# Convolution and state mixer of a two-layer decoder trunk: rows of (4 tokens, 32 channels) replaced by rows of (8 tokens, 16 channels), with both ways through DRAM

## The chip, the cores and the metric

The kernel runs on all 8 cores of one Trainium2 chip. Each core computes one row of the batch (2048 tokens of 1024 channels) by itself. The metric is the device time of the slowest core in microseconds (us). The profile is of one execution, on the slowest core of it (core 5). Engines are named as in the profile: PE is the matmul engine, DVE the vector engine, ACT the scalar engine (evictions, tanh, gelu, silu), SP the engine that issues most DMAs, POOL the one that loads the weights.

## The reference

```python
for l in range(2):
    h = rms_norm(x, norm1[l])
    z = h @ w_in                                  # 512 | 1024 | 512 | 3 x 1024
    gates = sigmoid(z[..., 2048:] + b_gate)
    y_a = s5_mixer(z[..., :512]) @ ssm_w_proj     # 32 groups of 16 channels, 64 complex states each
    y_b = conv_module(z[..., 512:1536])           # GLU, causal depthwise conv of 31 taps, layer norm over 512, silu, @ w_proj
    y_c = pool_mixer(z[..., 1536:2048])           # causal means over 2, 4, 8, 16 tokens, grouped product, @ w_proj
    x = x + (gates[0] * y_a + gates[1] * y_b + gates[2] * y_c) @ w_out
    h = rms_norm(x, norm2[l])
    x = x + (silu(h @ w_gate) * (h @ w_up)) @ w_down
return rms_norm(x, final_norm)
```

The state mixer is a diagonal complex recurrence h[t] = a h[t-1] + B u[t], y = Re(C h) + D u, then gelu and a gate g * sigmoid(g @ w_glu + b). B and C are computed on the chip from the raw parameters.

## The kernel before

Everything is kept transposed, channels on the 128 partitions and tokens along the columns, in four blocks of 512 columns (block b holds the tokens t with t mod 4 = b). Products of the normed input H run as chains of 8 matmuls of 128x512 into one of 8 PSUM banks (`proj8`). The weights come in 512 KB pieces through a ring of six slots (`slot`, order in `slot_order`), issued by POOL.

Per layer, `layer(l)` first projects: `u_blk` the state mixer's input, `p_blk` the pooling's, `c_blk` the convolution's with its GLU. ACT or DVE evicts into a staging tile STG, and `spread` moves that by SBUF-to-SBUF DMAs into rows: UD and HC hold, on a partition, (token mod 4, channel mod 32), and along the columns the rest of tokens and channels; UC likewise for the pooling. On such rows a convolution over tokens is a matmul with a small constant matrix.

- **Convolution**, `conv_by(b)`: for block b and each of 4 banks 9 taps x 4 channel groups, matmuls of 128x32 column tiles, 512 wide: 576 a layer, whose weights are nine slots ("cd"). ACT evicts each bank into CV[b].
- **State mixer.** `gens` builds its matrices (`powers`/`in_mats`: W1 into the state; `out_mats`: WC out of it; `inside`: KM within a piece of 8 tokens); layer 0's run during its first projections, layer 1's in layer 0's FFN. `st1(pt)` (PE, banks 0 to 3) forms the input of a quarter (8 groups), `scan(pt)` (DVE, 128x1024 products with rotation tables and 128x256 scans) runs the recurrence and writes HPREV, `st2(pt)` (PE) adds KM and WC parts, and ACT applies gelu into G. `ssm()` yields scan by scan, and the layer's loop steps it between projections, so that DVE's scans lie under PE's projections. `glu(b)` multiplies by w_glu.
- **Layer norm** of the convolution by blocks: `ln_sum(b)` on DVE (sums over the four channel tiles, squares for b < 2; ACT squares for b = 2, 3), `ln_stat(b)` on PE with a matrix of ones over all partitions, `ln_rs`, `ln_apply` (two 128x2048 DVE operations), `ln_silu` (ACT) into YB.
- **Pooling**, `pool_edge`, `pool_sums(m)`: column tiles on UC, evicted by ACT into PO; three small DVE operations correct the first tokens. `fold_scale`/`fold` make the pooling's output weights WPR.
- **Merge**, `merge(j, b, ...)`: for output tile j and block b, for each of the three branches a gate projection (8 matmuls of H) and a branch product (4 matmuls of G, YB or PO).

Each engine works off its instructions in the order in which the Python code emits them and waits for semaphores where an operand or a buffer requires it; nothing reorders them. The order after the projections was, in `layer`: conv of blocks 0 and 1, st2(0), ln_sum(0), st2(1), ln_sum(1), pooling with ln_stat(0), ln_stat(1) in between, ln_apply(0), st2(2), st2(3), ln_apply(1), conv(2), glu(0), glu(1), conv(3), glu(2), glu(3), fold, ln_stat(2), ln_stat(3), ln_silu(0), ln_silu(1), merge(0, 0), ln_apply(2), ln_apply(3), merge(0, 1), ln_silu(2), ln_silu(3), and the rest of the merge. Since YB was made by blocks, merge(0, b) needs YB of block b alone:

```python
pairs = [(wb[:, 1536 + kt * 128:1664 + kt * 128], YB[:, kt, b * 512:(b + 1) * 512]) for kt in range(4)]
aft = S["yb"][b]
```

Most instructions come from helpers, whose lines the profile shows: L254 matmul, L243 ACT, L224 and L232 DVE with two or three operands, L261 one DMA, L270 several DMAs under one semaphore, L841 the scan.

## Time and profile before

| | |
|---|---|
| Median of 3 runs | 2069.91 us (2069.27 to 2070.36) |
| Profiled execution, slowest core | span 2067.5 us (cores 2063.7 to 2067.5) |
| PE busy | 1983.7 us (96%) |
| DVE busy | 1005.5 us (49%) |
| ACT busy | 675.9 us (33%) |
| POOL busy | 87.2 us (4%) |
| DMA | 156.31 MB, mean 76 GB/s |

The span is on the profiler's clock, from the first to the last instruction of the slowest core; the time of a run contains a little more. Layer 0's mixers run from about 50 to 530 us (projections to 190, convolution to 283 mixed with the rest, then merge), its output product and FFN to about 1072; layer 1 begins there and has its mixer tail at 1183 to 1277. Busy shares are means over stages that differ: what a stage is limited by is read from that stage. A wait for several semaphores is put down to the one that came last.

### The profile page before, as it was taken

To read this page: it belongs to the slowest core of one execution; us is meant where nothing else is said; L and a number is where in the kernel's file an instruction comes from. 1 tells how busy PE (TensorE), PEld (TensorE's weight loads), DVE (VectorE), ACT (ScalarE), POOL (GpSimd) and SP (SyncE) were. 2 spreads that over 40 slices of the span, in tenths; PEclk is the share of its full clock that TensorE was granted. 3 is DMA by queue.
4 is the path that set the end of the run, shared out by engine and by line. 5 is a ranking of instruction groups with operands and counts; after the bars stand their busy time and mean duration, and the time that the engine had idled before them with its cause. 6 is when DMAs were issued, how large, how long until landed. Compare 5 with 4: busy or idle time off the path is not lost.

```text
span 2067.5 us, 31143 instructions; the slowest of 8 cores (2063.7 to 2067.5 us)
## 1 busy us (share of the span) xinstructions
PE 1983.7 (96%) x11536; PEld 918.4 (44%) x11536; DVE 1005.5 (49%) x1480; ACT 675.9 (33%) x1122; POOL 87.2 (4%) x164
## 2 busy tenths in 40 slices
PE   3799899999999999999999989999999999999996
PEld 1344544444444444444444454444444444444443
DVE  6789654444454444433353885444446223233235
ACT  6633672222333203115242258322224110101123
POOL 1001000000000000000000000000000000000000
PEclk9899999999999999999999999999999999999998
DMA  9537242212422213135378645312252220413103
GB/s 238 123 67 141 51 102 41 41 21 41 143 52 52 62 23 70 26 67 99 86 199 163 140 86 79 81 23 41 39 145 42 41 41 1 72 31 51 31 11 163
DMA packets 57235, 156.31 MB, mean 76 GB/s; under 512 B 6016, under 2 KB 26880, under 8 KB 54528
## 3 DMA queue, kind: packets, MB, share of 16 engines
q0 software_dynamic: 22032, 79.14, 23.6%
q1 hardware_dynamic: 32176, 72.03, 11.7%
q10 hardware_dynamic: 2880, 3.15, 0.6%
q8 instruction: 96, 1.57, 0.3%
q14 instruction: 51, 0.42, 0.1%
HBM read 193.58 MB, written 25.17 MB: 106 GB/s over the span
## 4 chain that ended last, share of the span: by engine, by line
PE 92%; DVE 3%; ACT 3%; issue 2%; DMA 0%; DVEq 0%; ACTq 0%; POOLq 0%
PE ps L254 92%; ACT sq_s L243 1%; DVE h L232 0%; DVE gt L224 0%; ACT po L243 0%; DMA slot<-wts 0%; ACT ph L243 0%; DVE idx L228 0%; DVE cv L224 0%; ACT yb L243 0%; DVE x L232 0%; ACT rs_s L243 0%; ACT g L243 0%; DVE acce L232 0%; DVE kst L232 0%
## 5 line engine op out<-in xcount | busy, mean ns | idle before, releaser
L254 PE MATMUL ps<-h,slot 128*128 128x512 bf16 x5376 | 1203.9, 380 | 8.0 <-DVE h L232 6.6
L254 PEld LDWEIGHTS ps<-h,slot 128*128 128x128 bf16 x5376 | 525.8, 98 | 642.2 <-issue 18.3
L224 DVE TENSOR_TENSOR actb<-ps,sgf 128x512 bf16<-128x512 f32 x176 | 121.5, 692 | 419.2 <-PE ps L254 407.0
L254 PE MATMUL ps<-actb,slot 128*128 128x512 bf16 x1408 | 305.9, 379 | 0.0
L243 ACT ACTIVATE sgf<-ps 128x512 f32<-128x512 f32 x176 | 105.1, 597 | 594.2 <-PE ps L254 585.1
L232 DVE SCALAR_TENSOR_TENSOR acc<-gt,ps 128x512 f32<-128x512 f32 x180 | 123.5, 688 | 238.7 <-PE ps L254 233.8
L243 ACT ACTIVATE gt<-ps,hb 128x512 f32<-128x512 f32 x192 | 130.7, 686 | 330.7 <-PE ps L254 330.7
L254 PEld LDWEIGHTS ps<-actb,slot 128*128 128x128 bf16 x1408 | 137.6, 98 | 165.9 <-issue 0.2
L224 DVE TENSOR_TENSOR x<-ps,x 128x512 f32<-128x512 f32 x192 | 130.3, 690 | 134.9 <-PE ps L254 134.9
L261 POOL DMA_DIRECT2D slot<-wts x150 | 79.3, 532 | 1816.5 <-PE ps L254 1778.5
L254 PE MATMUL ps<-mg,slot 128*128 128x512 bf16 x512 | 115.0, 386 | 5.6 <-DVE mg L232 5.6
L243 ACT ACTIVATE sq_rb<-x 128x512 bf16<-128x512 f32 x128 | 77.4, 627 | 118.6 <-DVE x L232 62.9
L254 PE MATMUL ps<-g,slot 128*128 128x512 bf16 x384 | 94.0, 379 | 0.0
L232 DVE SCALAR_TENSOR_TENSOR h<-x,cols_s,rs_rb 128x512 bf16<-128x512 f32 x96 | 64.7, 746 | 45.2 <-ACT rs_rb L243 45.2
L254 PEld LDWEIGHTS ps<-mg,slot 128*128 128x128 bf16 x512 | 50.8, 99 | 68.8 <-issue 10.6
L254 PE MATMUL ps<-yb,slot 128*128 128x512 bf16 x256 | 65.7, 379 | 2.3 <-DVE acce L232 2.3
L254 PE MATMUL ps<-po,wpr 128*128 128x512 bf16 x256 | 65.7, 379 | 0.0
L254 PE MATMUL ps<-hc,slot 128*32 128x512 bf16 x1152 | 63.7, 379 | 0.0
L232 DVE SCALAR_TENSOR_TENSOR x<-ps,x 128x512 f32<-128x512 f32 x64 | 41.8, 685 | 35.2 <-PE ps L254 35.2
L254 PEld LDWEIGHTS ps<-g,slot 128*128 128x128 bf16 x384 | 37.3, 98 | 46.1 <-issue 1.7
L243 ACT ACTIVATE stg<-ps 128x512 bf16<-128x512 f32 x64 | 36.9, 594 | 50.1 <-PE ps L254 43.6
L243 ACT ACT_TABLE_LOAD x32 | 41.1, 1283 | 35.3 <-PE ps L254 29.3
(130 smaller groups left out, 1195.8 us busy)
## 6 DMA issues: line engine op xcount, KB each, us to landing
slot<-wts POOLq DMA_DIRECT2D x150, 512.0 KB, 6.7
x<-xT SPq DMA_DIRECT2D x16, 512.0 KB, 17.6
x<-xT SPq DMA_DIRECT2D x4, 2048.0 KB, 16.3
x_mid<-x SPq DMA_DIRECT2D x4, 2048.0 KB, 8.2
x<-x_mid SPq DMA_DIRECT2D x4, 2048.0 KB, 17.5
outT<-x SPq DMA_DIRECT2D x4, 2048.0 KB, 6.4
uc<-stg SPq DMA_DIRECT2D x64, 64.0 KB, 7.0
hc<-stg SPq DMA_DIRECT2D x32, 128.0 KB, 2.8
```

The lines of the kernel that those rows point to most:

```text
L224: return (eng or dve).put(lambda e: e.tensor_tensor(out=out, in0=a, in1=b, op=op), after)
L232: return dve.put(lambda e: e.scalar_tensor_tensor(out=out, in0=a, scalar=s, in1=b, op0=op0, op1=op1), after)
L243: return act.put(lambda e: e.activation(out=out, in_=a, func=func, **kw), after)
L254: ins = e.matmul(out, lhsT=a, rhs=b, start=start and i == 0, stop=stop and i == n - 1, **kw)
L261: eng.put(lambda e: e.dma_start(out=out, in_=in_), list(after) + [d.tok], tok)
```

## The change

The rows become (8 tokens, 16 channels): partition 16 t + c holds token mod 8 = t and channel mod 16 = c, for 32 groups of 16 channels, which are the state mixer's own groups. What it does, part by part:

- x is packed so that token mod 8 and the pair of halves fit the new rows. u and h go to their rows through DRAM: `stage` writes a block's staging tile (512 KB) to u_mid or h_mid, and `gather` reads it back with two DMAs on the rows.
- `conv_by(i)` works on a quarter of the groups: 5 taps per group, full 128x128 matmuls of 256 columns, 160 a layer; ten per bank, and two ACT evictions of 256 columns per bank into CV[i].
- `st1` is 16 matmuls into 64 columns each, in pairs. `st2(pt)` has 8 full KM matmuls and 16 of WC with 64 rows each, 256 (255) wide. It now runs inside the scan of the next quarter (step 5 of `scan(pt + 1)`), where only banks 4 to 7 are in the rotation; that of quarter 3 comes after the first pooling. HP, the state before each piece, has one buffer for all quarters.
- The gelu goes to GS and by `bring_back` to DRAM (eight DMAs of 16 partitions) and, when these have landed, by one read of 512 KB into a quarter of G.
- `inside()` makes KM's first rows with 32 small matmuls in one bank, after all four `out_mats`; one write to k_mid and 8 reads lay out KM. `out_mats` writes WC on DVE without ACT's copies, `powers` and `in_mats` have half the pieces.
- The layer norm is on these rows: the sum over channels is a sum over the 8 groups of CV[i] and over 16 partitions (EF, EB: block matrices) and over all four quarters, accumulated in two banks that are kept. `ln_apply(i)`, `ln_silu(i)` follow when all four are in; the silu goes to CSQ and by `bring_back` through y_mid into a quarter of YB. All four quarters are needed for any block of the merge: `aft = S["yb"]`.
- The convolution's weights are ten slots, and "glu" comes after them. pack, unpack and the constants follow the new rows.

The core of the diff:

```diff
         def conv_by(i):
+            S["cvt"][i] = tc = []
+            for k in range(4):
+                bk = bank()
...
+                        t = mm(ps[:, bk, 256 * e:256 * e + 256],
+                               [(w[:, (n % 16) * 128:(n % 16) * 128 + 128], HC[:, g, 4 - a:260 - a])], after,
+                               start=a == 0, stop=a == 4)
...
         def st2(pt):
+            bs = [bank() for _ in range(4)]
+            after = S["hprev"] + S["ud"] + out["k"]
+            for i in range(2):
+                for j in range(4):
+                    g = 8 * pt + 4 * i + j
+                    t = mm(ps[:, bs[j], 256 * i:256 * i + 256], [(KM[:, g], UD[:, g])], after + [bank_free[bs[j]]], stop=False)
+                    after = []
+                for ri in range(2):
+                    for j in range(4):
+                        g = 8 * pt + 4 * i + j
+                        r = slice(64 * (g % 2), 64 * (g % 2) + 64)
+                        t = mm(ps[:, bs[j], 256 * i + 1:256 * i + 256],
+                               [(WC[r, g // 2, ri, 1:9].rearrange("p a b -> p (a b)"), HP[r, g // 2 - 4 * pt, ri, 0:255])],
+                               [], tp=(64 * (g % 2), 0), start=False, stop=ri == 1)
...
+            tw, tr = bring_back(s_g, pt, GS, G[:, pt].rearrange("p b x -> p (b x)"), te, [], 0)
...
+        def stage(eng, mid, b, k, toks):
+            o = mid.rearrange("(m p) x -> p m x", p=128)[:, :, 512 * b:512 * b + 512]
+            t = dma(eng, o, STG[k][:, :], d_stg[k], toks)
...
+        def bring_back(mid, i, src, dst, after, dst_after, k):
+            rows = mid.rearrange("(g c) (t x) -> c g t x", c=16, t=8)
+            t = dmas(sp, [(rows[:, 8 * i:8 * i + 8, t], src[16 * t:16 * t + 16]) for t in range(8)], d_back[k], after)
+            return t, dma(sp, dst, mid[128 * i:128 * i + 128], d_back[k + 1], [t] + dst_after)
...
+        def ln_silu(i):
+            ys = CSQ[i % 2]
+            te = []
+            for r in range(8):
+                g = 8 * i + r
+                te.append(actv(ys[:, r], CV[i][:, r], AF.Silu, [S["ln"][i], S["lnc"]] + S["csq_free"][i % 2],
+                               bias=LNC[:, 2, g:g + 1], scale=LNC[:, 1, g:g + 1]))
+            S["silu"][i] = te[-1]
+            tw, tr = bring_back(s_y, i, ys, YB[:, i], te, S["tab_end"] + S["ls_free"][0] + S["ls_free"][1] + S["wgs"], 2)
...
-                    aft = S["yb"][b]
+                    aft = S["yb"]
...
         def ssm():
+                    if i == 5 and pt:
+                        st2(pt - 1)
...
         pool_edge()
         pool_sums(0)
+        st2(3)
+        for m in range(1, 4):
+            pool_sums(m)
+        for i in range(4):
+            ln_sum(i)
+            ln_stat(i)
+        fold_scale()
+        S["glu"] = slot(l, "glu", 0)
+        ln_apply(0)
+        glu(0)
+        ln_silu(0)
+        ln_apply(1)
...
+        ln_apply(3)
+        glu(3)
+        fold([slot(l, "wpc", h) for h in range(2)])
+        ln_silu(3)
...
         merge(0, 0, ws, True)
```

How the change moves instructions, at three places of layer 0. First DVE, at the end of the last scan (hprev or hp is what the scan writes, la, lt or ls the sums and csq the squares of the layer norm, edge and po the pooling's first tokens). Before:

```order
L224 TENSOR_TENSOR tmp<-tab_80,tmp 128x1024
L224 TENSOR_TENSOR hprev<-tmp 128x4x256 [waits s_dve]
L224 TENSOR_TENSOR la<-cv_68 128x1024 [waits s_dve,s_act]
L224 TENSOR_TENSOR lt_87<-la 128x512 [waits s_dve,d_stg6]
L224 TENSOR_TENSOR csq_91<-cv_68 128x2048
L224 TENSOR_TENSOR la<-cv_69 128x1024 [waits s_dve,s_act]
L224 TENSOR_TENSOR lt_88<-la 128x512 [waits s_dve]
L224 TENSOR_TENSOR csq_92<-cv_69 128x2048
L224 TENSOR_TENSOR edge<-edge,up 128x16 [waits s_act]
L224 TENSOR_TENSOR edge<-edge,cols_s 128x16 [waits s_dve]
```

Now, from the last of the four triples of edge operations on:

```order
L230 TENSOR_TENSOR edge<-edge,up 128x16 [waits s_act]
L230 TENSOR_TENSOR edge<-edge,cols_s 128x16 [waits s_dve]
L230 TENSOR_TENSOR po<-edge,up 128x8x2 [waits s_dve]
L230 TENSOR_TENSOR la<-cv_69 128x1024
L230 TENSOR_TENSOR ls_86<-la 128x512 [waits s_dve]
L230 TENSOR_TENSOR csq_96<-cv_69 128x2048
L230 TENSOR_TENSOR la<-cv_70 128x1024 [waits s_dve]
L230 TENSOR_TENSOR ls_87<-la 128x512 [waits s_dve]
L230 TENSOR_TENSOR csq_97<-cv_70 128x2048
L230 TENSOR_TENSOR la<-cv_71 128x1024 [waits s_dve]
```

The sums of the layer norm stood behind the scan; now they stand behind all four edge corrections, and the sums of all quarters follow one another.

Then PE, in the last projections before the convolution, around the fourth first-stage group (ud,w); s_act and s_dve are waits for ACT and DVE. Before:

```order
L254 MATMUL ps<-h,slot_56 128x512 [waits s_dve,d_slot2]
L254 MATMUL ps<-h,slot_56 128x512 x7
L254 MATMUL ps<-h,slot_56 128x512 [waits s_act]
L254 MATMUL ps<-h,slot_56 128x512 x7
L254 MATMUL ps<-ud,w_67 128x256 [waits s_dve]
L254 MATMUL ps<-ud,w_67 128x256 x15
L254 MATMUL ps<-h,slot_57 128x512 [waits s_dve,d_slot3]
L254 MATMUL ps<-h,slot_57 128x512 x7
```

Now:

```order
L260 MATMUL ps<-h,slot_57 128x512 [waits s_dve,d_slot2]
L260 MATMUL ps<-h,slot_57 128x512 x7
L260 MATMUL ps<-ud,km 128x256 [waits s_act]
L260 MATMUL ps<-ud,km 128x256 [waits s_dve]
L260 MATMUL ps<-ud,km 128x256 [waits s_act] x2
L260 MATMUL ps<-hp,wc 128x255 x8
L260 MATMUL ps<-ud,km 128x256 x4
L260 MATMUL ps<-hp,wc 128x255 x8
L260 MATMUL ps<-h,slot_57 128x512 [waits s_act]
L260 MATMUL ps<-h,slot_57 128x512 x7
L260 MATMUL ps<-ud,w_68 64x256 x16
```

A second stage (ud,km and hp,wc) of quarter 1 stands between two projections, and its first matmuls wait for the evictions of the banks.

Last PE, at the first step of the merge; slot,wgs are fold's matmuls, d_back3 is the arrival of YB from DRAM. Before:

```order
L254 MATMUL ps<-csq_92,onesh 128x512 [waits s_act]
L254 MATMUL ps<-csq_92,onesh 128x512 x3
L254 MATMUL ps<-h,slot_58 128x512 [waits s_act,d_slot4,d_slot5]
L254 MATMUL ps<-h,slot_58 128x512 x7
L254 MATMUL ps<-g,slot_59 128x512 [waits s_act]
L254 MATMUL ps<-g,slot_59 128x512 x3
L254 MATMUL ps<-h,slot_58 128x512 [waits s_act]
L254 MATMUL ps<-h,slot_58 128x512 x7
L254 MATMUL ps<-yb,slot_59 128x512 [waits s_act]
L254 MATMUL ps<-yb,slot_59 128x512 x3
```

Now:

```order
L260 MATMUL ps<-slot_59,wgs 128x512 [waits s_dve,s_act]
L260 MATMUL ps<-slot_59,wgs 128x512 [waits s_dve]
L260 MATMUL ps<-h,slot_60 128x512 [waits s_act,d_slot0,d_slot5]
L260 MATMUL ps<-h,slot_60 128x512 x7
L260 MATMUL ps<-g,slot_55 128x512 [waits s_act]
L260 MATMUL ps<-g,slot_55 128x512 x3
L260 MATMUL ps<-h,slot_60 128x512 [waits s_act]
L260 MATMUL ps<-h,slot_60 128x512 x7
L260 MATMUL ps<-yb,slot_55 128x512 [waits s_act,d_back3]
L260 MATMUL ps<-yb,slot_55 128x512 x3
```

The statistics (lt,onesf and csq,onesh) have gone from here to the front of the gates, and the first product of YB waits for a DMA, where it waited for ACT.

## Rows read from the trace of the kernel before

**Rows 1.** the page: busy us (share) xinstructions by engine; chain that ended last

```profile
PE 1983.7 (96%) x11536; PEld 918.4 (44%) x11536; DVE 1005.5 (49%) x1480; ACT 675.9 (33%) x1122; POOL 87.2 (4%) x164
...
PE 92%; DVE 3%; ACT 3%; issue 2%; DMA 0%; DVEq 0%; ACTq 0%; POOLq 0%
```

**Rows 2.** windows: us, busy (xcount) of PE PEld DVE ACT POOL, clock, DMA, GB/s

```profile
190.00:283.00 93.00, 85.51 (x1370) 45.32 (x1363) 59.47 (x73) 61.74 (x108) 6.88 (x13) 0.96 0.47 87
...
1072.00:1113.00 41.00, 41.00 (x196) 18.91 (x194) 5.39 (x8) 13.86 (x24) 2.94 (x7) 1.00 0.96 186
1183.00:1277.00 94.00, 87.45 (x1392) 47.38 (x1391) 65.84 (x80) 60.94 (x108) 6.87 (x13) 0.96 0.52 90
```

**Rows 3.** PE timeline, layer 0: start, us, operation xcount [idle <-releaser]

```profile
57.90 6.51 PE L254 MATMUL ps<-h,slot 128*128 128x512 bf16 x16 [3.31 <-DVE h L232]
...
100.86 3.15 PE L254 MATMUL ps<-ud,w 128*128 128x256 bf16 x16 [4.47 <-ACT stg L243]
...
122.06 1.92 PE L254 MATMUL ps<-ud,w 128*128 128x256 bf16 x16
123.81 27.79 PE L254 MATMUL ps<-h,slot 128*128 128x512 bf16 x128
...
189.56 15.78 PE L254 MATMUL ps<-hc,slot 128*32 128x512 bf16 x288
...
238.40 0.30 PE L254 MATMUL ps<-ud,km 128*32 128x256 bf16 x4
...
241.24 0.41 PE L254 MATMUL ps<-hprev,wc 128*32 128x255 bf16 x8
...
282.61 1.02 PE L254 MATMUL ps<-yb,slot 128*128 128x512 bf16 x4
```

**Rows 4.** PE timeline, layer 1: first stage and first YB matmul

```profile
1074.22 38.15 PE L254 MATMUL ps<-h,slot 128*128 128x512 bf16 x176
1112.20 1.91 PE L254 MATMUL ps<-ud,w 128*128 128x256 bf16 x16
...
1276.64 1.03 PE L254 MATMUL ps<-yb,slot 128*128 128x512 bf16 x4
```

**Rows 5.** PE timeline in layer 0's FFN: two groups of inside()

```profile
844.59 0.22 PE L254 MATMUL ps<-zero,fbt 128*32 128x32 bf16 x3
...
845.14 3.63 PE L254 MATMUL ps<-h,slot 128*128 128x512 bf16 x16
```

**Rows 6.** DVE timeline: tables, sums, apply, gating (layer 0), scan (layer 1)

```profile
104.11 0.76 DVE L224 TENSOR_TENSOR gt<-gt,gt 128x576 f32<-128x576 f32 x1
...
212.05 1.23 DVE L224 TENSOR_TENSOR la<-cv 128x1024 f32<-128x1024 f32 x1 [0.17 <-DVE hprev L224]
...
235.67 2.29 DVE L224 TENSOR_TENSOR cv<-cv,lt 128x2048 f32<-128x2048 f32 x1 [0.17 <-DVE cv L224]
...
253.23 2.48 DVE L232 SCALAR_TENSOR_TENSOR g<-ps,g 128x512 bf16<-128x512 f32 x4 [0.88 <-ACT ps L243]
...
1210.56 1.23 DVE L224 TENSOR_TENSOR hprev<-tmp 128x1024 bf16<-128x1024 f32 x1
```

**Rows 7.** ACT timeline, layer 0: table load, evictions of WPR, silu

```profile
208.86 1.28 ACT L243 ACT_TABLE_LOAD   x1 [2.72 <-PE ps L254]
...
273.07 4.03 ACT L243 ACTIVATE wpr<-ps 128x512 bf16<-128x512 f32 x8
...
279.54 5.75 ACT L243 ACTIVATE yb<-cv,cols_s 128x512 bf16<-128x512 f32 x8
```

**Rows 8.** DMA issues (KB each, us to landing), and the timeline of SP

```profile
hc<-stg SPq DMA_DIRECT2D x32, 128.0 KB, 2.8
...
km<-k_mid SPq DMA_DIRECT2D x4, 512.0 KB, 5.9
...
ud<-stg ACTq DMA_DIRECT2D x16, 128.0 KB, 11.5
...
71.81 2.49 SPq L270 DMA_DIRECT2D ud<-stg  x4
```

More of the change, by code:

```diff
@@ L286, in quad @@
     def quad():
-        k = min((k for k in (0, 4) if k in turn["from"]), key=lambda k: max(turn["at"][k:k + 4]))
+        k = min((k for k in (0, 4) if all(k + i in turn["from"] for i in range(4))), key=lambda k: max(turn["at"][k:k + 4]))
         turn["gen"] += 1
@@ L626, in gens @@
         yield from out_mats(3)
[L627 to L631 removed]
+        yield from inside()
         out["re"] = [free[0], free[1], free[2], out["kpe"], wc[3][-1]]
@@ L1220, in layer @@
                 step(sc, 1)
-        km_load(1)
-        while S["sums"] < 2:
-            step(sc)
-        for _ in conv_by(0):
-            step(sc, 2)
+        S["cv_free"] = cv_free
+        for i in range(3):
+            for _ in conv_by(i):
+                step(sc, 2)
         while S["sums"] < 4:
             step(sc)
-        for _ in conv_by(1):
+        for _ in conv_by(3):
             step(sc, 2)
```

536 lines of the change are left out of this document (247 added, 289 removed).

## The prediction

> **What bounds the kernel now.** I read the page's busy times and its chain of waits first, then the windows, then the timelines of PE, DVE, ACT and SP around the mixers. PE is busy 96% of the span and makes up 92% of the chain [rows 1]: time leaves when PE loses work and comes back when PE has to wait. So the question is not how much matmul work the change saves but how long PE stands still in its new order. The mixer tails are where PE has slack today: 7.5 us idle of 93 in layer 0 and 6.6 of 94 in layer 1 [rows 2]. There DVE and ACT are busy for about 60 of the 93 us, under PE's work. The profiled execution spans 2067.5 us; the runs' median, 2069.91, is 2.4 above it, and I add these 2.4 at the end. About 0.2% (4.1 us) is what a measurement can tell from no change.
>
> **What it removes from PE,** per layer:
> - Convolution: 576 column tiles at 15.78/288 = 0.055 us [rows 3] are 31.6 us; 160 full tiles of 256 columns at half of a 512-wide matmul's 27.79/128 = 0.217 [rows 3] are 17.4. **-14.2.**
> - First stage of the state mixer: 16 matmuls take 1.75 (122.06 to 123.81; 1.92 with their drain) [rows 3]; 16 half-width tiles, two side by side, would take 0.88, four times: **-3.5**. No row here has two tiles side by side along the output columns at 64; the 32-wide ones do run four abreast (0.055 against 0.217), which is why I take the pairing. If not: 0.
> - Second stage: each quarter takes 3.05 (238.40 to 241.45, its last 8 matmuls starting at 241.24) [rows 3]; now 8 full tiles and 16 of 64 rows, 256 wide. Paired 1.75, one after another 2.6. I take 2.0, four times: **-4** (bounds -5.2 and -1.8).
> - Tables: in layer 0's FFN, where PE has no gap, 16 groups of the state mixer's inner matrix (two of them in the 0.55 us from 844.59 to 845.14) [rows 5] become 32 small matmuls, and 64 transposes become 32: **-6** once (bounds -4 and -7). At layer 0's start PE waits 4.47 us in that stage [rows 3], and DVE ends its tables at 104.9 [rows 6]. Now DVE merges eight pairs of half-height operations and waits for no copies by ACT, so that it ends near 98; PE waits for all the tables at once, but then has only 32 small matmuls, 48 projections at 0.217 and two first-stage groups to do. With some waiting for DVE and for banks the second of these groups ends at an estimated 115.4, not 123.8: **-8.4** (bounds 0 and -13).
>
> The rows show PE going from full matmuls to 32-column tiles without a gap (the convolution starts at 189.56 with no idle time noted) [rows 3]. The Trainium skill, "TensorEngine Tiling (Array Packing)", Key Properties, says that a mode switch drains the array, which speaks against the second stage here, with its 16 row-tiled matmuls between full ones, twice a quarter; no run so far has row tiles. A drain is bounded by the difference of 1.92 and 1.75 us [rows 3], 0.17; four switches in each of four quarters would be 2.7 per layer.
>
> **What it adds.** *Second stage in the middle of the projections.* Quarters 0 to 2 may only use banks 4 to 7, the ones the projections use. PE waits before, for their evictions (two or three ACT passes of 0.50, 4.03/8 [rows 7], and one on DVE of 0.62 [rows 6]: 1 to 1.9), and behind: the next bank comes free only after a gelu table load of 1.28, a first eviction, and the way there (2.25). 3.6 a quarter, three quarters: **+10.8** per layer (bounds 6 and 18, the latter if DVE's eviction stands behind two scan operations of 1.23 [rows 6]).
>
> *The end of the convolution.* In layer 0, 288 projection matmuls at 0.217 (62.4) follow that group, then two more first-stage groups, the convolution and three state quarters: 115.4 + 62.4 + 1.8 + 17.4 + 6 + 10.8 = 213.8. In layer 1, from 1112.2 [rows 4], there are 304 (65.9) and four groups: 1112.2 + 65.9 + 3.5 + 17.4 + 6 + 10.8 = 1215.8. The scans of layer 1 end at 1211.8 [rows 6], just before, so DVE does not move it.
>
> *The tail, counted from there.* Before, the layer norm was taken a block at a time: two blocks' sums were ready before the pooling, and the last two blocks were applied inside the merge. Now statistics add up over all four quarters, and the first merge step needs all of YB. Step by step:
> 1. Pooling and the last state quarter: 20+28+44+76 = 168 column tiles (9.2 us), 2 for the state quarter, two waits of about 2 for ACT: 15. Four evictions at 0.50 and the edge operations: **18.4** (bounds 15 and 22). DVE has these edges in its queue ahead of the sums and cannot begin them earlier.
> 2. Sums on DVE: 1.23 and half of that for the sums, 2.29 for the square of a whole 128x2048 tile [rows 6], 4.2 with the gaps, for two quarters, and 1.9 for the two whose square is ACT's: 30.6. The last statistics matmuls, mean, variance, logarithm and exponential with two table loads of 1.28 [rows 7]: **37.2**.
> 3. DVE then applies and gates in turn: 4 x (2 x 2.29 + 2.48) [rows 6] = 28.2, to **65.4**. PE's 64 gate matmuls (14 us) lie beside this, and its last eight matmuls for the pooling's weights wait in banks that DVE's gates release.
> 4. ACT copies those (it has them ahead of the last silu) and makes the last silu quarter, 8 x 0.45 (half-size pieces of 0.72, 5.75/8 [rows 7], with their fixed part): **70**.
> 5. The last quarter goes to DRAM and back: SP issues eight pieces at 0.62 (2.49/4 [rows 8]), 5.0; they land 2.3 later (2.8 for the existing spreads of 128 KB [rows 8]); then a read of 512 KB that is issued after all eight landed. The nearest rows are the 5.9 median of km [rows 8] and less when the DMA engines are quieter; I take 4.2. **82** (bounds 78 and 90).
>
> So the first YB matmul, at 282.61 before [rows 3], comes at 213.8 + 82 = 295.8: **+13**. In layer 1 it is 1215.8 + 82 = 1297.8 against 1276.64 [rows 4]: **+21**. PE has work for about 39 of these 82 us (pooling 10, state quarter 2, statistics 5, gates 14, the rest 8, part of it at the lower clock); 43 are idle in each layer, against 7 today.
>
> [...]
>
> *The u path of layer 1* now goes to DRAM and back while the DMA engines are 96% busy (1072 to 1113) [rows 2]. The present spreads there take 11.5 us [rows 8]; a write and a gather in sequence take up to twice that, against a slack of about 17 us for the last block: 80 of the 176 matmuls ahead of the first stage [rows 4] come after it. **+4** (bounds 0 and 10).
>
> *The clock.* After 3.31 us of idling 16 matmuls took 6.51 us instead of 16 x 0.217 = 3.5 [rows 3], that is at 1.2 GHz instead of 2.4. Behind a stall of 43 us the merge pays this 3 once, and the statistics matmuls some 1: **+4** per layer (bounds 2 and 10).
>
> The convolution's evictions, twice as many at half the size, and the convolution's one more weight slot cost nothing: ACT is busy 33% [rows 1] and the slots are loaded ahead.
>
> **Sum:** 13 + 21 + 4 + 8 - 6 = +40 (savings ahead of the first YB matmul are already in the 13 and 21). 2067.5 + 40 + 2.4 = **2110 us**.
>
> **Rivals.**
> *A, the saving wins (the other side).* All that PE loses is 2 x 21.7 + 8.4 + 6 = 57.8 us. If the tail were hidden as today and only the middle waits cost their 21.6, the kernel would come to 2070 - 36 = 2034; with those hidden as well, 2012. The mechanism: DVE's and ACT's passes between the edges and the last silu run on the new rows in half the 51 us of steps 2 to 4, so that gates and pooling cover them. It decides where the 43 us of idle tail fall under about 21 per layer. Against it: the sums stand behind the edges in DVE's order, and the applies are the same 128x2048 operations as in [rows 6]. Chance 0.09.
> *B, the same,* within 4.1 us: the tail about 20 us shorter per layer. 0.03.
> *C, dearer trips.* The round trip takes 15 to 20 us, as a landing of 11.5 for one half [rows 8] would make it, or the u path takes all its 10: +9 to +20, 2119 to 2130. For it: eight strided pieces of 512 B rows. 0.18.
> *D, shorter tail,* with SP issuing faster than 0.62 and landings of 2 us, and the pooling's edges done by 15: -10 to -25, 2085 to 2100. 0.15.
> *E, no pairing of 64-row or 64-column tiles, or drains between modes:* 1.8 x 2 + 3.5 x 2, or 2.7 x 2, on the sum: 2115 to 2121. 0.08.
> The forecast itself (2100 to 2119): 0.47.
>
> **Range.** 2085 to 2133 takes in C, D and E and the bounds of the tail. Faster 0.09, same 0.03, slower 0.88.
>
> **What would show it.** In the changed profile: PE idle time of 30 us or more between the last convolution matmul and the first YB matmul in each layer, ended by a DMA (YB from its DRAM copy); waits of 3 to 4 us around each of the three middle state quarters, with an ACT table load in them; the convolution at 17.5 us per layer; DVE the busiest engine of the tail. The prediction is wrong if that idle time is under 21 us per layer, or if the first YB matmul of layer 1 follows the end of the convolution by less than 60 us.

## The result, and the profile after

The changed kernel takes 2165.03 us (median), the kernel before 2069.91: a ratio of 1.0457, 95% interval 1.0443 to 1.0472, or +95 us. The forecast was +40 (2110, range 2085 to 2133). The sign was right, the forecast less than half of what was measured. A few executions of most kernels ran in a slower state: every ratio here leaves them out, while the medians are over all executions, which lifts them by up to 1.7 us.

The profiled execution spans 2168.1 us on its slowest core (core 5), 100.6 above the one before; 44.5 of them come before the first YB matmul of layer 0 (327.14 against 282.61 [rows 3]), 55.3 between that and layer 1's (1049.4 against 994.0 [rows 3, 4]), and 0.7 behind. The prediction had 13 for the first part and 27 for all the rest. This execution took 2169.63 us, 4.6 above the median, and its span is 60.6 us over the forecast's.

The page of the changed kernel, first its busy times, then the DMA packets, the chain that ended last, and the convolution's matmuls (busy time, mean ns of one, idle time before them):

```profile
PE 1962.5 (91%) x9696; PEld 907.7 (42%) x9696; DVE 975.3 (45%) x1426; ACT 639.0 (29%) x1092; POOL 84.1 (4%) x164
...
DMA packets 99685, 178.81 MB, mean 82 GB/s; under 512 B 18912, under 2 KB 68576, under 8 KB 96992
...
PE 81%; DMA 9%; ACT 4%; SPq 3%; issue 2%; DVE 2%; ACTq 0%; DVEq 0%
...
L260 PE MATMUL ps<-hc,slot 128*128 128x256 bf16 x320 | 42.3, 298 | 29.1 <-ACT cv L249 17.0
```

PE is busy for 21 us less than before, where the prediction's savings of work come to 49.4 (2 x 21.7 + 6); more on this below. Its share of the chain fell from 92% to 81% [rows 1]. In its place stand DMA with 9% and SP's queue with 3%, which had next to nothing. DVE and ACT, which the prediction made the heads of the tail, have 2% and 4%, hardly other than before.

PE's timeline in layer 0 (start, us, operation xcount, in brackets the idle time before it and what ended it):

```profile
98.01 1.06 PE L260 MATMUL ps<-wc,fbt 128*32 128x128 bf16 x32 [6.34 <-DVE wc L230]
105.36 1.92 PE L260 MATMUL ps<-ud,w 128*64 128x256 bf16 x16 [6.29 <-DMA ud<-u_mid]
...
205.39 12.99 PE L260 MATMUL ps<-hc,slot 128*128 128x256 bf16 x102 [2.12 <-ACT gs L249]
218.64 1.91 PE L260 MATMUL ps<-hc,slot 128*128 128x256 bf16 x16 [0.26 <-DMA slot<-wts]
222.02 1.91 PE L260 MATMUL ps<-hc,slot 128*128 128x256 bf16 x16 [1.46 <-DMA slot<-wts]
225.66 1.91 PE L260 MATMUL ps<-hc,slot 128*128 128x256 bf16 x16 [1.73 <-DMA slot<-wts]
227.50 0.64 PE L260 MATMUL ps<-uc,ident_s 128*32 128x4 bf16 x64
...
229.96 0.61 PE L260 MATMUL ps<-ud,km 128*128 128x256 bf16 x4
230.50 0.61 PE L260 MATMUL ps<-hp,wc 64*128 64x255 bf16 x8
...
245.21 9.28 PE L260 MATMUL ps<-uc,pt 128*32 128x512 bf16 x120 [10.89 <-ACT gs L249]
...
327.14 1.87 PE L260 MATMUL ps<-yb,slot 128*128 128x512 bf16 x4 [18.36 <-DMA yb<-y_mid]
```

The convolution's matmuls are about as fast as forecast at full clock (the last 16 start at 225.66 and are left at 227.50: 0.115 us each, against 0.109); all of them take 21.2 us a layer (42.3 for both), against 17.4, as the granted clock was 0.83 in part of that stretch. But the convolution waits three times for its own weights, and it is over at 227.5, not at 213.8. Behind it stands a wait that no term of the sum had: 10.89 us, put down to ACT's gelu into GS. The wait for YB is 18.36. In layer 1:

```profile
1133.06 26.63 PE L260 MATMUL ps<-h,slot 128*128 128x512 bf16 x112 [6.24 <-ACT stg L249]
1161.76 1.06 PE L260 MATMUL ps<-ud,w 128*64 128x256 bf16 x16 [2.08 <-DMA ud<-u_mid]
...
1244.75 2.29 PE L260 MATMUL ps<-hc,slot 128*128 128x256 bf16 x10 [5.55 <-DMA hc<-h_mid]
...
1282.91 6.96 PE L260 MATMUL ps<-hc,slot 128*128 128x256 bf16 x40 [17.04 <-ACT cv L249]
...
1376.51 1.86 PE L260 MATMUL ps<-yb,slot 128*128 128x512 bf16 x4 [17.58 <-DMA yb<-y_mid]
```

Here the last quarter of the convolution, 40 matmuls, stands for 17.04 us behind an eviction into CV. ACT and SP say what these waits are. First ACT's timeline of the changed kernel, then SP's, each layer 0 and then layer 1:

```profile
242.99 2.07 ACT L249 ACTIVATE gs<-ps 128x512 bf16<-128x512 f32 x4 [10.51 <-DMA g_mid<-gs]
...
304.46 4.05 ACT L249 ACTIVATE csq<-cv,lnc_s 128x256 bf16<-128x256 f32 x8
...
1281.93 3.04 ACT L249 ACTIVATE cv<-ps,lnc_s 128x256 f32<-128x256 f32 x8 [19.38 <-DMA uc<-stg]
```

```profile
210.61 5.80 SPq L276 DMA_DIRECT2D g_mid<-gs  x8
242.97 0.34 SPq L267 DMA_DIRECT2D g<-g_mid  x1
...
302.42 4.44 SPq L276 DMA_DIRECT2D y_mid<-csq  x8
316.19 0.34 SPq L267 DMA_DIRECT2D yb<-y_mid  x1
316.63 3.77 SPq L276 DMA_DIRECT2D y_mid<-csq  x8
322.19 0.34 SPq L267 DMA_DIRECT2D yb<-y_mid  x1
...
1262.63 16.64 SPq L276 DMA_DIRECT2D g_mid<-gs  x8
```

The eight writes of gelu's quarter 2 were issued from 210.61 to 216.41, and SP stood at the read behind them until 242.97; the last piece landed 27 us after its issue. GS is one buffer, so the gelu of quarter 3 waited for that landing, and through PSUM so did PE. In layer 1 it is ACT's eviction into CV of quarter 2 that stands, for 19.38 us: this tile lies where the staging tiles lay, and the pooling's spreads (uc<-stg) had not left them. Eight of these spreads stood in SP's queue behind a read of g until 1255.5, and the slowest spread took 21.7 us to land; the next eight writes of g took SP 16.64 us to issue. At the end SP issued the last silu's writes at 316.63, though the silu itself had ended at 308.5: it stood at the read of quarter 2 until that quarter's write had landed.

What goes on while a piece of 64 KB takes 27 us, the windows show (us, busy (xcount) of PE, PEld, DVE, ACT, POOL, granted clock, share of the DMA engines, GB/s), changed kernel first, then the kernel before:

```profile
200.00:210.00 10.00, 7.07 (x54) 4.77 (x52) 10.00 (x14) 5.56 (x11) 0.80 (x2) 0.83 1.11 217
210.00:220.00 10.00, 9.74 (x90) 8.45 (x88) 6.32 (x6) 7.20 (x18) 3.17 (x6) 1.00 1.09 190
220.00:230.00 10.00, 6.18 (x123) 4.33 (x121) 0.00 (x0) 4.10 (x11) 1.58 (x3) 1.00 1.05 159
230.00:245.00 15.00, 3.90 (x56) 1.94 (x52) 0.53 (x3) 4.26 (x10) 0.00 (x0) 0.72 1.01 188
...
1240.00:1280.00 40.00, 19.41 (x160) 14.80 (x160) 23.14 (x24) 8.69 (x20) 4.02 (x8) 0.80 1.04 184
```

```profile
200.00:210.00 10.00, 9.90 (x266) 6.86 (x262) 9.72 (x13) 3.49 (x5) 1.06 (x2) 1.00 1.06 188
...
220.00:230.00 10.00, 9.77 (x85) 3.75 (x78) 2.84 (x9) 6.46 (x14) 0.00 (x0) 0.79 0.00 0
```

The DMA engines are full for 45 us in layer 0 and for 40 in layer 1; before, they were full from 190 to 210 (1.00 and 1.06) and idle from 220 to 230. PE now uses up a slot in 16 full matmuls, 1.8 us, where 64 column tiles took 3.5 (64 x 0.055 [rows 3]), so POOL gets the slots back about twice as fast and asks for the next ones at once: 12 loads between 195 and 250, 6.3 MB, just when the pooling's spreads and gelu's pieces are under way too. The ten slots of the convolution alone are 5.2 MB, 28 us at the 190 GB/s of these rows; up to six of them can be there when it begins, and the last three were late. By queue, between 195 and 250 (packets, MB, share of 16 engines; q0 carries the weights, q1 the rest):

```profile
q0 software_dynamic: 1728, 6.29, 69.8%
q1 hardware_dynamic: 5816, 3.57, 30.0%
```

The Trainium skill, "DMA: Bandwidth & Descriptors", Queues, rings and completion order, says that each DMA engine takes turns between the queues that have work for it; no run here shows the turns.

### The profile page after: what moved, and what is told of

Its sections match the earlier page's. It is cut to its first block, busy times and chain, and to the rows that moved or that the text cites. A ratio compares the mean times of both kernels' runs of the same rounds, so it can differ in the third digit from the quotient of the medians.

```text
span 2168.1 us, 27445 instructions; the slowest of 8 cores (2140.5 to 2168.1 us)
## 1 busy us (share of the span) xinstructions
PE 1962.5 (91%) x9696; PEld 907.7 (42%) x9696; DVE 975.3 (45%) x1426; ACT 639.0 (29%) x1092; POOL 84.1 (4%) x164
## 4 chain that ended last, share of the span: by engine, by line
PE 81%; DMA 9%; ACT 4%; SPq 3%; issue 2%; DVE 2%; ACTq 0%; DVEq 0%
PE ps L260 81%; SPq L276 2%; DMA u_mid<-stg 2%; DMA y_mid<-csq 2%; DMA g_mid<-gs 1%; DMA uc<-stg 1%; DMA ud<-u_mid 1%; DMA h_mid<-stg 1%; ACT csq L249 1%; ACT sq_s L249 1%; DMA hc<-h_mid 1%; DVE la L230 0%; ACT L249 0%; DMA yb<-y_mid 0%; ACT po L249 0%
## 5 line engine op out<-in xcount | busy, mean ns | idle before, releaser
L260 PE MATMUL ps<-h,slot 128*128 128x512 bf16 x5376 | 1214.2, 383 | 19.2 <-DVE h L238 7.0
L260 PE MATMUL ps<-g,slot 128*128 128x512 bf16 x384 | 98.9, 393 | 9.2 <-DVE g L238 9.2
L260 PE MATMUL ps<-yb,slot 128*128 128x512 bf16 x256 | 67.4, 387 | 35.9 <-DMA yb<-y_mid 35.9
L260 PE MATMUL ps<-hc,slot 128*128 128x256 bf16 x320 | 42.3, 298 | 29.1 <-ACT cv L249 17.0
L260 PE MATMUL ps<-po,wpr 128*128 128x512 bf16 x256 | 65.7, 379 | 0.0
L238 DVE SCALAR_TENSOR_TENSOR stg<-tg,ps 128x512 bf16<-128x512 f32 x32 | 22.0, 688 | 73.1 <-ACT tg L249 73.1
## 6 DMA issues: line engine op xcount, KB each, us to landing
x<-xT SPq DMA_DIRECT2D x4, 2048.0 KB, 18.7
```

The lines of the kernel that those rows point to most:

```text
L238: return dve.put(lambda e: e.scalar_tensor_tensor(out=out, in0=a, scalar=s, in1=b, op0=op0, op1=op1), after)
L260: ins = e.matmul(out, lhsT=a, rhs=b, start=start and i == 0, stop=stop and i == n - 1, **kw)
```

## The experiments

Two theories of the missing 55 us, beside the prediction's own 82 us of tail. **P, the pile-up**: weights that are used up in some 20 us, with the spreads and the pieces of g in the same stretch, fill the DMA engines, and whatever waits for a transfer next (GS, CV, a slot) is late. **Q, the standing queue**: SP issues in order and stands at each read until the write ahead of it has landed, so that later writes and spreads leave late. P expects that taking weight traffic away removes waits that have nothing to do with weights; Q that taking the reads out of the way does. All ratios are to the kernel before in the same measurement, and the changed kernel is 2165.0. The rows are those of each run's slowest core, which isn't the same one in every run; where the other cores differ, the text says so.

### One weight slot for the convolution

```diff
-[("cd", i) for i in range(10)]
+[("cd", i) for i in range(1)]
```

> The changed kernel, but the convolution takes all its 160 matmuls from one weight slot: nine of its ten slots per layer (4.7 MB) are not loaded, and its output uses the wrong taps for most groups. Theory P (pile-up): what was missed in the prediction is mostly waiting for transfers that land late because the ten weight slots, the pooling spreads and the G trip share DMA engines that are busy throughout the convolution (share 1.0 to 1.2). Then the waits of 10.9 us for the gelu of quarter 3 (layer 0), 17.0 us for the convolution's third evicted quarter (layer 1) and 3.5 us for the weights (layer 0) go: 25 to 36 us faster, 2130 to 2140. Theory Q (SP's order): the late landings come from SP, which holds spreads and writes back behind reads that wait for their write to land. Then only the 3.5 us and some small change go: 2158 to 2164.

Measured: 2134.01, ratio 1.0304 (1.0284 to 1.0325), 31 us faster than the changed kernel, as P said. PE's timeline in this run, and its window of 220 to 230:

```profile
205.40 18.19 PE L260 MATMUL ps<-hc,slot 128*128 128x256 bf16 x150 [2.12 <-ACT gs L249]
...
230.66 6.68 PE L260 MATMUL ps<-uc,pt 128*32 128x512 bf16 x120 [0.32 <-ACT gs L249]
...
312.48 1.87 PE L260 MATMUL ps<-yb,slot 128*128 128x512 bf16 x4 [19.45 <-DMA yb<-y_mid]
```

```profile
220.00:230.00 10.00, 8.95 (x169) 5.99 (x167) 0.53 (x3) 7.37 (x19) 0.53 (x1) 1.00 0.33 57
```

Only weight loads were taken away, and with them went the wait for GS (10.89 to 0.32) and layer 1's 17.04 for CV. The DMA share of that window fell from 1.05 to 0.33. All eight cores agree: PE's waits for GS and CV up to the first YB matmul, both layers together, were 28.7 to 47.1 us in the changed kernel (mean 37.7) and are 11.2 to 14.2 here (mean 12.8), of which some 11 are the short waits around the quarters. This is the price of all nine loads that were taken away, not of the one that the change added; in the kernel before PE had no idle time in front of the old convolution's matmuls, which took nine slots. The wait for YB stayed: it is another price.

### The reads of g behind all four writes

```diff
-            tw, tr = bring_back(s_g, pt, GS, ...)
+            tw = put_out(s_g, pt, GS, te, 0)
+            S["g_rd"].append((pt, tw))
...
         st2(3)
+        g_reads()
```

> The changed kernel, but the reads that bring the first three gelu quarters back from DRAM are issued behind the last second stage, so that SP does not stand at them while pooling spreads and h trips are behind them. Theory Q: the third evicted quarter of layer 1 waits for its spread only because SP stood at the read of quarter 1 (1250.4 to 1255.1) and h trips behind it: the 17.0 us shrink to under 8, the kernel is 10 to 20 us faster, 2145 to 2155. Theory P: SP's order is not the cause, the spreads land as late: within 5 us, 2160 to 2170.

Measured: 2150.04, ratio 1.0386 (1.0365 to 1.0406), 15 us faster, as Q said. PE's timeline, one row of each layer:

```profile
229.89 1.91 PE L260 MATMUL ps<-hc,slot 128*128 128x256 bf16 x16 [1.80 <-DMA slot<-wts]
...
1258.83 11.60 PE L260 MATMUL ps<-hc,slot 128*128 128x256 bf16 x80 [14.97 <-ACT gs L249]
```

Q holds for half of it: with SP free, the waits for GS and CV fall from a mean of 37.7 us to 25.6 over the eight cores, and on the slowest one layer 0's for GS and layer 1's for CV are gone. But the slots are as late as before, and in layer 1 14.97 us for GS stand instead. Waits of that kind were there before, on other cores (10.0 to 12.9 us on five of them), and two cores of this run still wait over 10 us for CV.

### A second gelu buffer

```diff
+    GS3 = at("gs3", [8, 256], BF16, o_x + 40960)
...
+            gt_ = GS3 if pt == 3 else GS
```

> The changed kernel, but the gelu of quarter 3 has a tile of its own, so that it does not wait for quarter 2's write to DRAM to land. If the 10.9 us at this wait in layer 0 are on the path: -9 to -11 us, 2154 to 2156, with the wait gone in layer 0 and nothing changed in layer 1 (0.3 us there). If the gates' read of G, or DVE's sums, wait as long afterwards: within 3 us.

Measured: 2166.36, ratio 1.0452 (1.0417 to 1.0487): nothing. On the slowest core, core 0, the wait behind the convolution is gone and one stands inside it; the second row is from the changed kernel, on its core 2:

```profile
233.22 5.85 PE L261 MATMUL ps<-hc,slot 128*128 128x256 bf16 x40 [12.58 <-ACT cv L250]
...
225.10 6.85 PE L260 MATMUL ps<-hc,slot 128*128 128x256 bf16 x40 [7.13 <-ACT cv L249]
```

What is late on core 0 is the eviction into CV of quarter 2, which waited 17.9 us for the pooling's spreads there. But the second buffer didn't bring that wait about: it stood in the changed kernel too, on other cores. In layer 0 three of its eight cores wait over 3 us for CV, and four of this run's; in layer 1 it waits 17.04 us for CV on core 5 and 12.8 to 12.9 for GS on cores 1, 3 and 6. So which buffer is late differs from core to core of one execution. Over the eight cores the waits for GS and CV fell from a mean of 37.7 us to 32.1; the slowest core, which gives the time, gained nothing. A buffer more didn't remove the cause.

### Gelu straight into G

```diff
-            gs = GS[:, :].rearrange("p (i j) c -> p j i c", i=2)
+            gs = G[:, pt].rearrange("p b x -> p (b x)").rearrange("p (i j c) -> p j i c", i=2, j=4)
```

> The changed kernel without the trip of the gelu through DRAM: the gelu writes straight into G on the rows of the state mixer, so the gates and their product use wrongly placed values. Weights, pooling spreads and the h trip stay. If the loads of the ten weight slots alone keep the DMA engines full (theory P with the weights as the load): the waits for the spreads ahead of the convolution's buffers stay at 10 us or more in each layer, 2150 to 2165. If it is the trip's 512-byte pieces, in SP's order and on the engines (theory Q, or P with the trip as the load): the waits in and behind the convolution are gone but for the weights' few us, 2130 to 2145.

Measured: 2149.49, ratio 1.0368 (1.0346 to 1.0391), 15.5 us faster, between the two expectations. In layer 0 three slot waits (1.13, 1.29 and 2.32 us) stay and no long one for CV, as the second had it; in layer 1 14.52 us for CV stay, as the first had it, and 12.9 or more on seven of the eight cores. The trip of g takes its part in the pile-up, but weights and spreads keep it up in layer 1 without it.

### Silu straight into YB

```diff
-            ys = CSQ[i % 2]
+            ys = YB[:, i].rearrange("p (r x) -> p r x", r=8)
```

> The changed kernel without the trip of the layer norm's output through DRAM: the silu writes straight into YB, on the rows of the layer norm, so the convolution branch's product uses wrongly placed values. It prices the trip. The prediction took 12 us for it in each layer; the trace has 18.4 and 17.6 us of waiting at the first YB matmul. If these waits are the trip: 34 to 40 us faster, 2125 to 2131. If the merge then waits for something else behind (weights of the merge, the clock): 20 to 30 faster.

Measured: 2129.32, ratio 1.0294 (1.0274 to 1.0314), 36 us faster: the trip costs 18 us a layer, as PE's waits of 18.36 and 17.58 say. The prediction had 12.

### Layer norm before the pooling, read of YB deferred

DVE gets the sums and applies ahead of the pooling's edges; PE's pooling lies under them; each read of YB is issued behind the next quarter's write; in the merge the products of YB come last.

```diff
-        pool_edge()
-        pool_sums(0)
         st2(3)
         for i in range(4):
             ln_sum(i)
             ln_stat(i)
+        for i in range(4):
+            ln_apply(i)
+        pool_edge()
+        for m in range(4):
+            pool_sums(m)
...
+            S["y_rd"] = [(i, tw)]
```

> The changed kernel with another order of the tail and nothing else moved: the last second stage and the layer norm's sums stand ahead of the pooling, all four applies follow each other on DVE ahead of the gating, each quarter's silu is written to DRAM before the read of the quarter ahead of it is issued (with semaphores of their own), the pooling's weights are copied behind the last silu, and the first two merge steps do all their other work ahead of the product with YB. If the tail is bounded by the chain sums, applies, silu, trip, as the prediction had it, the stretch from the end of the convolution to the first YB matmul falls from 99.6 and 86.7 us to 55 to 65: 50 to 65 us faster, 2100 to 2115. If it is bounded by the engines' load (ACT above all) or by landings that stay late, it falls by under 20 in each layer: 2125 to 2150. The waits inside the convolution stay as they are in both cases.

Measured: 2117.71, ratio 1.0233 (1.0216 to 1.0250), 47 us faster, between the two expectations and nearer the first. PE's timeline:

```profile
232.34 5.85 PE L260 MATMUL ps<-hc,slot 128*128 128x256 bf16 x40 [12.38 <-ACT cv L249]
...
309.38 1.89 PE L260 MATMUL ps<-yb,slot 128*128 128x512 bf16 x8
```

YB is no longer waited for, and from the end of the convolution (238.2) to the first YB matmul there are 71 us, where the changed kernel has 99.6 and the first expectation 55 to 65. The other cores have 68 to 88 in layer 0 and 68 to 72 in layer 1; the changed kernel has 84 to 101 and 80 to 87. The pile-up stays, as 12.38 for CV.

### That tail, with the queues relieved

Reads of g deferred, GS3, CV of quarters 2 and 3 exchanged, u's gathers of layer 1 on SP and not on ACT:

```diff
-            tw, tr = bring_back(s_g, pt, GS, ...)
+            tw = put_out(s_g, pt, gt_, te, 0)
...
-                ud_gather(act, 1)
+                ud_gather(sp)
```

> e5, and four things on the transfers: reads of gelu quarters 0 to 2 issued behind the last second stage, a gelu tile of its own for quarter 3, the two convolution buffers that wait for pooling spreads used first and last instead of second and third where the weights of the state mixer's first stage free an earlier one, and layer 1's gathers of u issued by SP instead of ACT. Theory Q (SP's order and what waits behind it) with the pile-up only as load: 25 to 35 us faster than e5, as the 27 us of layer 0's and layer 1's big waits and the 6 us at layer 1's start go. Theory P alone (the loads land as late whatever the order): at most 10 us faster than e5, the waits turn up at other places.

Measured: 2106.24, ratio 1.0171 (1.0154 to 1.0188), 11.5 us under the last one: just above P's bound, far from Q's. How the four edits share this was not tried. Layer 0 lost its wait for CV and got one of 8.38 for G; layer 1 got 14.51 for u in front of the first stage and 15.20 for GS. It is the fastest version of the whole change that computes all of it, and 37 us behind the kernel before.

### The state mixer alone on the new rows

Built from the kernel before: tables, first and second stage, u and g as in the change, but with two buffers for the gelu and the second stages where they were before; the convolution, its weights, the layer norm by blocks and YB as before. One thing of the order moved: the last convolution block stands ahead of the gates.

```diff
-            S["ud"].append(spread(b, k, UD, te + S["ra_free"]))
+            S["ud_wait"].append((b, stage(act if l else sp, s_u, b, k, te)))
...
+            tw, tr = bring_back(s_g, pt, GS[k], G[:, pt].rearrange("p b x -> p (b x)"), te, [], 0)
```

> One part of the change alone: the kernel before with the state mixer on rows of (8 tokens, 16 channels) (u and the gelu through DRAM, the small inner matrices, the two-abreast first stage and the row-tiled second stage), while the convolution, the layer norm by blocks, YB and the order of the tail stay those of before, except that both last convolution blocks stand ahead of the gates. The second stages stand behind the second convolution block, as before. If the 95 us come from the convolution and the layer norm on the new rows (weights, trips and the tail behind them), this part alone is faster than before by what it takes off PE: two layers of 3.5 and 3.5 (second stage at the 2.17 us that the changed kernel's trace has against 3.05), 6 in the FFN and 4 at the start, less about 8 for u at the start of layer 1: 2045 to 2060. If the trips of u and of the gelu are what costs: 2075 or more.

Measured: 2091.97, ratio 1.0104 (1.0088 to 1.0120): 21 us slower than before, as the second expectation had it: the trips cost more than PE's savings. PE's timeline, a gate group of layer 0, then three rows of layer 1:

```profile
259.69 16.09 PE L255 MATMUL ps<-g,slot 128*128 128x512 bf16 x64 [12.11 <-DMA g<-g_mid]
...
1092.51 26.46 PE L255 MATMUL ps<-h,slot 128*128 128x512 bf16 x112 [8.94 <-ACT stg L244]
...
1124.30 1.92 PE L255 MATMUL ps<-ud,w 128*64 128x256 bf16 x16 [5.32 <-DMA ud<-u_mid]
...
1274.98 15.33 PE L255 MATMUL ps<-g,slot 128*128 128x512 bf16 x64 [12.87 <-DMA g<-g_mid]
```

### The same without the trip of g

```diff
-            tw, tr = bring_back(s_g, pt, GS[k], G[:, pt].rearrange("p b x -> p (b x)"), te, [], 0)
+            gs = G[:, pt].rearrange("p b x -> p (b x)").rearrange("p (i j c) -> p j i c", i=2, j=4)
```

> The state mixer alone on the new rows (2092.0), with the gelu written straight into G on its rows, so that no piece of g goes to DRAM and back; what the gates and the merge multiply is then not the permuted g, and their size and order stay. If the two waits of 12.1 and 12.9 us in front of the gates are the price of that trip and nothing takes their place, 2064 to 2074 us, level with the kernel before. If the DMA engines are full with weights in any case and the wait moves to the next buffer (the gates' weight slot, the pooling's rows), 2080 or more.

Measured: 2063.41, ratio 0.9965 (0.9953 to 0.9977), 28.6 us under the last one. So with the old convolution the wait does not move to another buffer: g's trip is worth its two waits (25.0) and a little more. That the old convolution leaves the DMA engines more room for it fits, and is not shown by itself. Without g's trip the new rows of the state mixer are 7 us under the kernel before, with the trip of u still paid; what part of this the moved convolution block has was not tried.

### The same with the trip, other work ahead of the gates

```diff
         S["glu"] = slot(l, "glu", 0)
+        ln_stat(2)
+        ln_stat(3)
+        fold([slot(l, "wpc", h) for h in range(2)])
         glu(0)
```

> The state mixer alone on the new rows, the trip kept, but the statistics of the layer norm's last two blocks and the pooling's weights (8 matmuls) stand ahead of the gates, and the load that these need is issued ahead of the last trip. PE then has 6 to 7 us of work inside each of the waits of 12.1 and 12.9 us: 2076 to 2081 us. If ACT, which copies the pooling's weights into a tile that the last gelu quarter occupies until it has landed in DRAM, is held by that landing and holds the gates' tanh in its turn, 2085 to 2092.

Measured: 2083.57, ratio 1.0064 (1.0046 to 1.0082), 8.4 us faster, between the two expectations. PE's waits for g are 5.32 and 6.17 us, 6.8 and 6.7 less, which are 13.5; the profiled execution became 12.2 shorter, the median only those 8.4. With the next run, which ties with it, it is the fastest version on new rows that computes everything.

### The gather of u a block later

```diff
-                ud_gather(act, 1)
+                ud_gather(act, 2)
```

> The run with the reordered gates (2083.6), but in layer 1 ACT issues the gather of u's block b after it has evicted block b + 2, not b + 1, so that it stands less long at a write that has not landed. There the write of block 0 took 21 us to land, ACT stood 13.4 us and PE 8.0. If ACT's standing is the price at the start of layer 1, PE's wait falls to 0 to 3 us and the time to 2075 to 2080. If the ways of u through DRAM are late in any case, the wait goes to the first stage (1.8 us now, then 7 or more) and the time stays at 2082 to 2086.

Measured: 2083.06, ratio 1.0084 (1.0058 to 1.0111): nothing, as the second expectation had it. PE's timeline at the start of layer 1, and the window around it:

```profile
1098.97 12.21 PE L255 MATMUL ps<-h,slot 128*128 128x512 bf16 x48 [2.27 <-ACT stg L244]
...
1118.59 1.92 PE L255 MATMUL ps<-ud,w 128*64 128x256 bf16 x16 [7.40 <-DMA ud<-u_mid]
```

```profile
1080.00:1100.00 20.00, 17.16 (x78) 7.36 (x76) 0.00 (x0) 5.03 (x10) 1.05 (x2) 0.98 1.03 187
```

The wait of 7.97 us for a staging tile fell to 2.27, the one of 1.81 at the first stage rose to 7.40: 9.8 and 9.7 in sum. Where the standing is done changes nothing. That the DMA engines, at 1.03 in this window, set when u is there fits this; no run here takes their load away at this place.

### The whole change without the trips of g and YB, with one weight slot and the other tail

```diff
-[("cd", i) for i in range(10)]
+[("cd", i) for i in range(1)]
...
-            ys = CSQ[i % 2]
+            ys = YB[:, i].rearrange("p (r x) -> p r x", r=8)
```

> The changed kernel with three prices taken out at once: one weight slot for the whole convolution (its 160 matmuls read the same 16 tiles), gelu and silu written straight into G and YB without the way through DRAM (what the gates and the merge multiply is then not permuted), and the tail in the order of the run with the reordered tail. The ways of u and h through DRAM stay. If the pile-up of transfers in the convolution's stretch and the two trips are the whole of the 95 us beyond what the savings bring, it is level with the kernel before or under it: 2060 to 2080. If the tail that needs all four quarters costs by itself what the prediction gave it (70 us from the convolution's end against some 58 before, and 20 more in layer 1), 2085 to 2100.

Measured: 2078.36, ratio 1.0042 (1.0027 to 1.0057): 87 of the 95 us are gone, near the upper end of what the first expectation gave. PE's timeline of layer 1's start:

```profile
1086.94 26.10 PE L260 MATMUL ps<-h,slot 128*128 128x512 bf16 x112 [7.51 <-ACT stg L249]
...
1118.08 1.92 PE L260 MATMUL ps<-ud,w 128*64 128x256 bf16 x16 [5.04 <-DMA ud<-u_mid]
```

The waits for u (12.5 here, 6.0 in layer 0) remain, and a tail of 71 us in layer 0 (220.6 to 291.8), in which PE waits for DVE and ACT. So even with these prices gone the change as a whole doesn't beat the kernel before. The prices don't add up: 31 (one weight slot), 47 (tail) and 15.5 (trip of g) by themselves are about 94, and together, with YB direct as well, 87.

## Why the prediction went wrong

**Right.** At full clock PE's own work is near the forecast: 0.115 us for a matmul of the convolution (0.109), 1.06 for a first-stage group in pairs with its drain (0.88), 2.17 for a second-stage quarter with its switches (2.0). The waits around the three middle quarters are 9.3 us in layer 0 (10.8) and about 5 in layer 1. DVE's part of the tail is right too: from the pooling's edges to the last silu (steps 2 to 4) layer 0 takes 50.9 us (257.6 to 308.5), forecast 51.6. Rival A, in which the saving wins, needed under 21 us of idle time in a tail; 18.36 and 10.89 for two waits alone are more.

**Wrong, the step that failed first:** "the convolution's one more weight slot cost nothing ... the slots are loaded ahead". That was argued from the number of slots and never from the bytes of the stretch. The 12 slot loads between 195 and 250 are 6.3 MB of 9.9 that moved there, and the kernel before already had its DMA engines full at 188 GB/s early in the old convolution, where PE used up a slot in 3.5 us and not in 1.8. The price of the loads, with what piles up behind them, is the 31 us of the run with one weight slot; by the rows of the profiled core: in layer 0 the three slot waits (3.45) and 10.89 for GS, in layer 1 17.04 for CV; together 31.4.

**Wrong, step 5 of the tail:** the trip of YB, with 5.0 for the writes' issue, 2.3 until they land and 4.2 for the read. The last quarter's trip took no more than that (316.63 to 327.14), but SP is in order: the last quarter's writes left 8.1 us after its silu was done (308.5 to 316.6), because SP stood at the read of the quarter before, whose pieces took 9 us to land with the DMA engines at 0.99. From the last silu to the first YB matmul there are 18.6 us, against a forecast of 12. The prediction looked at what stands ahead of the sums in DVE's queue, but not at what stands in SP's. The time without the trip, 36 us for both layers, is 12 more than the two terms of 12.

**Missed in the tail, step 1:** the last state quarter was costed with "two waits of about 2 for ACT". GS has one buffer for all quarters, and its release is a landing in DRAM; that edge stands in the code. A second buffer alone gave nothing, though: the edge is dear only where the landing is late, and there other buffers are late as well, by how much each differs from core to core.

**Mis-sized: the clock, +4 a layer.** The matmuls of H, G, YB and of the pooling's weights are the same in number in both kernels, but busy for 18.7 us longer in sum (1214.2, 98.9, 67.4 and 7.1 against 1203.9, 94.0, 65.7 and 5.3), only the pooling's 2.6 shorter (21.9 against 24.5); and the convolution's are 7.5 over the forecast for both layers (42.3 against 34.8), some 2 of these by the 0.115. The mean granted clock of the core is 0.961, before 0.988; the eight matmuls of H right behind the first YB product of layer 0 take 3.57 us, the next eight 1.89. These make up most of the 28 us by which PE's busy time fell less than forecast. What of it is in the kernel's time, no run here takes apart.

**Mis-sized: the u path of layer 1, +4 (bounds 0 and 10).** PE stands 6.24 and 2.08 us there, 8.3 in all, inside the bounds, and another 5.55 for h's trip, for which there was no term. In the kernel with the mixer alone a later gather only moves this wait. **The tables of layer 0** were forecast to give 8.4 at the first stage; its second group ends at 120.2 and not at 115.4, since PE waited 6.34 for DVE's tables, which were there at 98 as forecast, and then 6.29 for u, which also goes to DRAM and back there and had no term.

By layer: 13.7 of the 31 us that layer 0 is over its forecast lie before the convolution's end (227.5 against 213.8; 4.8 of them up to the first stage, 3.45 at slots, the rest in lower clock and smaller waits), and 17.6 in the tail (99.6 against 82: 10.89 for GS, 6.6 for YB). In layer 1 the waits for staging, u, h and CV come to 30.9 where 4 were forecast, and the tail to 86.7 against 82. Together that is 63 us; the profiled execution is 60.6 over its forecast, as what follows the last YB came out cheaper (0.7 for 4).

**Rival C**, dearer trips, was the right direction, at +9 to +20 much too small, because it saw the pieces alone and not what they run beside. What stays open: whether spreads from tile to tile on the new rows, without DRAM, would be cheaper than the trips of u and h, and how the 27 us of one write divide between its engines' queues and the landing itself; neither was tried. Of the kernels that compute everything none beats the one before.

## What to carry to other kernels

When a change makes PE use up its weights faster, divide the bytes by the new time and hold the rate against the GB/s at which the DMA engines are full in the trace: a stage that becomes short for PE may become bound by its weights, and then every other transfer of that stretch is late too. The buffer named in front of a wait is only the one that was late on that core: look at the other cores of the same execution before you name a cause. A second buffer for it gave nothing here, while taking traffic away removed the long waits for GS and CV on all eight cores. A way through DRAM is not its issue, landing and read: in an in-order queue each read that waits for its write also holds back the next quarter's write, so count the issuing engine's standing like that of any other.

## What the runs showed of the hardware that was not expected

The same write of 64 KB lands in 2.0 us or in 27.0: among the 32 pieces of g in layer 0's stretch of 140 to 260 us the median is 3.2. The DMA share in the slices of the long one is 1.09 to 1.01, with 69.8% of the engines' time for the weights.

Row tiles of 64 run in pairs, and the switch between them and full tiles has a small price: four full matmuls of 256 columns (0.44 us at 0.109, 0.46 at 0.115) or eight of 64 rows follow each other at 0.54 us (229.96 to 230.50, and on), so each switch costs an estimated 0.08 to 0.11, some 0.3 to 0.4 a quarter. The Trainium skill, "TensorEngine Tiling (Array Packing)", Key Properties, says that a change of tiling mode drains the array; the trace agrees, at less than the 0.17 that the prediction gave as the bound.

In layer 1 the wait behind a middle quarter is 0.84 us, not the 2.12 of layer 0: ACT loads no table ahead of its gelu there, while in layer 0 1.28 us of table load stand before it (203.36 to 204.65). PE's timeline of layer 1:

```profile
1206.51 3.61 PE L260 MATMUL ps<-h,slot 128*128 128x512 bf16 x16 [0.84 <-ACT gs L249]
```
